# Hybrid decoder layer on eight cores: prologue order, places of w_out slabs and x rows, and when weights are copied to bf16

### What is the reference?

```python
a = rms_norm(h, norm1_g[l])
z = a @ w_in[l]                                             # (B, S, IN_COLS)
q, k, v, u, sv, gates = jnp.split(z, split_points, axis=-1)
q = apply_rope(rms_norm(q...), cos, sin); k = apply_rope(rms_norm(k...), cos, sin)
o = diff_attention(q, k, v, lam)                            # causal, 8 heads
att_branch = (rms_norm(o, subln_g[l]) * (1.0 - lam_init)).reshape(...) @ w_att_out[l]
sgu = spatial_gating(gelu(u), gelu(sv), ...)
sgu_branch = sgu @ w_sgu_out[l]
g_att, g_sgu = jnp.split(jax.nn.sigmoid(gates + b_gate[l]), N_BRANCHES, axis=-1)
h = h + (g_att * att_branch + g_sgu * sgu_branch) @ w_out[l]
c = rms_norm(h, norm2_g[l])
up = causal_dwconv(c @ w_up[l], conv_w[l], conv_b[l])
gate_ff, val_ff = jnp.split(up, 2, axis=-1)
h = h + (gelu(gate_ff) * val_ff) @ w_down[l]
```

### What does the change do?

Three rows of x (n = 0, 1, 2) are loaded into the part of kT that holds the keys of tiles 1 to 3, and tile 0's residual for these rows reads them there. The first three w_out slabs of tile 0 are loaded into the part of vv for later tiles' values, behind tile 0's last woven gs slab, and the ones in it are set again afterwards. The first w_in slab is issued after row 1 has landed and the second after row 3; TensorE transposes rows 0 to 2 before the first v group and row 3 before the second. No copies are made in tile 0; tile 1 makes nine behind its last woven gs slab and two behind its last woven sg slab; tile 2 makes eleven and four. Other copies (ga, gs, at) than before are among them, and tiles 2 and 3 read them.

```diff
+EARLY = 3
+COPIED = (([], []),
+          ([("wo", b) for b in range(8)] + [("v", 0)], [("v", 1), ("v", 2)]),
+          ([("v", 3)] + [("ga", b) for b in (4, 0, 1, 2, 3, 5, 6, 7)] + [("gs", b) for b in (4, 5)], [("at", b) for b in (4, 0, 1, 2)]),
+          ([], []))
+FIRST_ROWS = ((0, 1, 2), (3,), (), ())
...
+        def kept_row(n):
+
+            return kTv[:, :, 512 * (n + 1):512 * (n + 2)].bitcast(F32)
...
         def xrow(kind, n):
-            if kind == "n1" and n in (2, 3):
-                return mg[:, 2048 * (n - 2):2048 * (n - 1)]
+            if kind == "n1" and n < 3:
+                return kept_row(n)
+            if kind == "n1" and n == 3:
+                return mg[:, 2048:4096]
...
+        def slab_source(nm, ti, b):
+
+            copied = any((nm, b) in COPIED[t][0] + COPIED[t][1] for t in range(NTILE) if t < ti or (t == ti and nm == "wo"))
+            if nm == "wo":
+                return (wob_d if copied else w_out_d)[b]
+            if nm == "at":
+                return (wab_d if copied else w_att_d)[b]
+            return (win_bf_d if copied else w_in_d)[first_block[nm] + b]
...
             for b in range(8):
-                plan.append((("wo", ti, b), w_out_d[b] if ti == 0 and b > 4 else wob_d[b], 16, 256))
+                if ti or b >= EARLY:
+                    plan.append((("wo", ti, b), slab_source("wo", ti, b), 16, 256))
...
+        def early_slab(b):
+
+            return vv[:, 130 * 32 * (b + 1):130 * 32 * (b + 1) + 4096]
...
                     for c in range(4):
                         if ti == 0 and b == 0:
-                            transposes("n1", c)
+                            for n in FIRST_ROWS[c]:
+                                transposes("n1", n)
...
-                if n == 1:
-                    e.wait_ge(*C.at(("row", "n1", 3)))
+                if n < 2:
+                    e.wait_ge(*C.at(("row", "n1", 1 + 2 * n)))
...
-                if slab == ("wo", 0, 0):
-                    e.wait_ge(*C.at(("cast", 4)))
-                if slab == ("wo", 1, 0):
-                    e.wait_ge(*C.at(("cast", 11)))
+                if slab[0] == "wo" and slab[2] == 0 and COPIED[slab[1]][1]:
+                    e.wait_ge(*C.at(("copied", slab[1]) + COPIED[slab[1]][1][-1]))
                 e.dma_start(out=wr[:, n % NS, 0:kd * ncol], in_=src).then_inc(*C.up(f"slab{n % NS}", ("slab", slab), 16))
-                if slab[0] in ("gs", "sg") and slab[1] < 2 and slab[2] < 4:
-                    b = slab[2] + (4 if slab[0] == "sg" else 0) + 5 * slab[1]
-                    if b < 8 and (slab[1] or b < 5):
-                        e.dma_start(out=wob_d[b], in_=w_out_d[b]).then_inc(*C.up("bf16_copies", ("cast", b), 16))
-                    elif slab[1] and b < 12:
-                        e.dma_start(out=vb_d[b - 8], in_=w_in_d[b]).then_inc(*C.up("bf16_copies", ("cast", b), 16))
+                ti = slab[1]
+                if slab == ("gs", 0, 3):
+                    e.wait_ge(*C.at("ones"))
+                    for b in range(EARLY):
+                        e.dma_start(out=early_slab(b), in_=w_out_d[b]).then_inc(*C.up(f"early{b}", ("slab", ("wo", 0, b)), 16))
+                if slab[0] in ("gs", "sg") and slab[2] == 3:
+                    for nm, b in COPIED[ti][0 if slab[0] == "gs" else 1]:
+                        to, src = copy_place(nm, b)
+                        e.dma_start(out=to, in_=src).then_inc(*C.up("bf16_copies", ("copied", ti, nm, b), 16))
...
             def res_load(ti, q):
-                for c in range(4):
+                for c in (3,) if ti == 0 else range(4):
...
                         piece = tfs(("res", ti, b // 2, c))[:, 256 * (b % 2):256 * (b % 2) + 256]
-                        e.wait_ge(*C.at(("ld", "res", ti, b // 2, c)))
+                        x_piece = piece
+                        if ti == 0 and c < 3:
+                            x_piece = kept_row(c)[:, b, :]
+                            if b % 2 == 0:
+                                await_slot(e, tfr, ("res", ti, b // 2, c))
+                        else:
+                            e.wait_ge(*C.at(("ld", "res", ti, b // 2, c)))
```

More of the change, by code:

```diff
@@ L138, in build @@
     wob_d = nc.dram_tensor("w_out_bf", [8, 128, 16 * 256], BF16, kind="Internal").ap()
-    vb_d = nc.dram_tensor("w_v_bf", [4, 128, 16 * 256], BF16, kind="Internal").ap()
+    win_bf_d = nc.dram_tensor("w_in_bf", [INC // 256, 128, 16 * 256], BF16, kind="Internal").ap()
+    wab_d = nc.dram_tensor("w_att_bf", [8, 128, 8 * 256], BF16, kind="Internal").ap()
     st = contextlib.ExitStack()
@@ L202, in ptile, with by_heads @@
             return scr[:, 512 * (n % 4):512 * (n % 4 + 1)].bitcast(BF16).rearrange("p (m q) -> p m q", m=2)
+        def kept_row(n):
+            return kTv[:, :, 512 * (n + 1):512 * (n + 2)].bitcast(F32)
+        def by_heads(t):
+            return t.rearrange("p (h x) -> p h x", h=8)
         def xrow(kind, n):
-            if kind == "n1" and n in (2, 3):
-                return mg[:, 2048 * (n - 2):2048 * (n - 1)]
+            if kind == "n1" and n < 3:
+                return kept_row(n)
+            if kind == "n1" and n == 3:
+                return mg[:, 2048:4096]
             return scr[:, 2048 * (n % 2):2048 * (n % 2 + 1)]
@@ L255, in build, with copy_place @@
         plan = []
+        first_block = {"q": 0, "k": 4, "v": 8, "u": 12, "sv": 16, "ga": 20, "gs": 28}
+        def slab_source(nm, ti, b):
[5 more added lines that the diff above has]
+            return (win_bf_d if copied else w_in_d)[first_block[nm] + b]
+        def copy_place(nm, b):
+            if nm == "wo":
+                return wob_d[b], w_out_d[b]
+            if nm == "at":
+                return wab_d[b], w_att_d[b]
+            return win_bf_d[first_block[nm] + b], w_in_d[first_block[nm] + b]
         for ti in range(NTILE):
-            for nm, base in (("v", 2048), ("q", 0), ("k", 1024), ("sv", 4096), ("u", 3072)):
+            for nm in ("v", "q", "k", "sv", "u"):
                 for b in range(4):
-                    plan.append(((nm, ti, b), vb_d[b] if nm == "v" and ti > 1 else w_in_d[base // 256 + b], 16, 256))
+                    plan.append(((nm, ti, b), slab_source(nm, ti, b), 16, 256))
             for jp in range(4):
-                plan.append((("gs", ti, jp), w_in_d[28 + jp], 16, 256))
+                plan.append((("gs", ti, jp), slab_source("gs", ti, jp), 16, 256))
             for jp in range(4):
@@ L264, in build @@
             for jp in MERGE_ORDER:
-                plan.append((("ga", ti, jp), w_in_d[20 + jp], 16, 256))
+                plan.append((("ga", ti, jp), slab_source("ga", ti, jp), 16, 256))
                 if jp >= 4:
-                    plan.append((("gs", ti, jp), w_in_d[28 + jp], 16, 256))
+                    plan.append((("gs", ti, jp), slab_source("gs", ti, jp), 16, 256))
                     plan.append((("sg", ti, jp), w_sgu_d[jp], 8, 256))
-                plan.append((("at", ti, jp), w_att_d[jp], 8, 256))
+                plan.append((("at", ti, jp), slab_source("at", ti, jp), 8, 256))
             for b in range(8):
-                plan.append((("wo", ti, b), w_out_d[b] if ti == 0 and b > 4 else wob_d[b], 16, 256))
+                if ti or b >= EARLY:
+                    plan.append((("wo", ti, b), slab_source("wo", ti, b), 16, 256))
         for tc in range(2):
@@ L280, in build @@
         slab_no = {key: n for n, (key, _, _, _) in enumerate(plan)}
+        def early_slab(b):
+            return vv[:, 130 * 32 * (b + 1):130 * 32 * (b + 1) + 4096]
         def wview(key):
+            if key[0] == "wo" and key[1] == 0 and key[2] < EARLY:
+                return early_slab(key[2]).rearrange("p (k n) -> p k n", k=16)
             n = slab_no[key]
@@ L340, in build @@
                     if ti == 0 and b == 0:
-                        bank_norm("n1", c)
+                        for n in FIRST_ROWS[c]:
+                            bank_norm("n1", n)
                     banks.turn(("v", ti, b, c))
@@ L698, in row_load @@
                 lane = n % 4 if kind == "n1" and n < 4 else n % 2
-                e.dma_start(out=xrow(kind, n), in_=src).then_inc(*C.up(f"ld_row{lane}", ("row", kind, n), 16))
+                e.dma_start(out=xrow(kind, n), in_=by_heads(src) if kind == "n1" and n < 3 else src).then_inc(*C.up(f"ld_row{lane}", ("row", kind, n), 16))
             def res_load(ti, q):
-                for c in range(4):
+                for c in (3,) if ti == 0 else range(4):
                     key = ("res", ti, q, c)
@@ L805, in row_rstd @@
                     e.wait_ge(*C.at(("merged", tile, 7) if kind == "n1" else ("made", "ot", tile, 7)))
-                e.activation(out=stg(kind, n), in_=xrow(kind, n), func=AF.Square, accum_out=col(stt, k)).then_inc(
+                to = by_heads(stg(kind, n)) if kind == "n1" and n < 3 else stg(kind, n)
+                e.activation(out=to, in_=xrow(kind, n), func=AF.Square, accum_out=col(stt, k)).then_inc(
```

(15 more changed lines are left out.)

### What does the profiler show before the change?

How to read it: one execution, slowest core, us unless ns; L and a number is a source line. 1 busy time by engine, 2 the same in 40 slices (tenths; PEclk the granted TensorE clock), 3 DMA queues, 4 the chain that set the end, 5 groups by cost and what they waited for, 6 DMA issues and landing times.

```text
span 3705.9 us, 54129 instructions; the slowest of 8 cores (3692.1 to 3705.9 us)
## 1 busy us (share of the span) xinstructions
PE 3611.3 (97%) x20872; PEld 1896.8 (51%) x20872; DVE 1427.8 (39%) x2165; ACT 1047.3 (28%) x1493; POOL 207.4 (6%) x392
## 2 busy tenths in 40 slices
PE   7989899999999999999999999999999999999999
PEld 4544666548555485554654444444444444444444
DVE  3562343623435234334334444441115555553001
ACT  2531135511565115674212222220102222221000
POOL 0000000000000000000000000000000000000000
PEclk9999999999999999999999999999999999999999
DMA  9898999999844998429964434456655434434564
GB/s 187 143 149 155 231 156 146 153 159 266 144 79 87 158 268 141 77 41 184 239 140 77 83 69 81 79 104 153 147 120 118 87 69 74 86 69 80 119 126 108
DMA packets 98314, 477.10 MB, mean 129 GB/s; under 512 B 11024, under 2 KB 11280, under 8 KB 54672
## 3 DMA queue, kind: packets, MB, share of 16 engines
q0 software_dynamic: 54720, 369.12, 56.7%
q1 hardware_dynamic: 43344, 104.51, 9.1%
HBM read 770.34 MB, written 46.14 MB: 220 GB/s over the span
## 4 chain that ended last, share of the span: by engine, by line
PE 91%; DMA 5%; ACT 1%; DVE 1%; issue 1%; SPq 0%; DVEq 0%; ACTq 0%; POOLq 0%
PE ps L645 33%; PE ps L475 26%; PE ps L660 16%; PE ps L487 10%; PE ps L536 3%; PE ps L523 2%; DMA sb_wr<-w_in 1%; DMA sb_wr<-w_sgu_out 1%; ACT sb_scr L898 1%; DMA sb_tf<-x 1%; DMA h_mid<-sb_tf 1%; DMA sb_scr<-h_mid 1%; PE ps L455 1%; DMA sb_scr<-x 0%; PE ps L462 0%
## 5 line engine op out<-in xcount | busy, mean ns | idle before, releaser
L645 PE MATMUL ps<-sb_kT,sb_wr 128*128 128x512 bf16 x5632 | 1216.1, 379 | 1.4 <-DVE sb_tf L1199 0.8
L645 PEld LDWEIGHTS ps<-sb_kT,sb_wr 128*128 128x128 bf16 x5632 | 550.9, 98 | 665.9 <-issue 2.1
L475 PE MATMUL ps<-sb_aT,sb_wr 128*128 128x512 bf16 x3584 | 824.2, 379 | 4.3 <-ACT sb_tg L832 2.5
L475 PEld LDWEIGHTS ps<-sb_aT,sb_wr 128*128 128x128 bf16 x3584 | 339.0, 98 | 421.5 <-issue 40.3
L940 ACT ACTIVATE sb_scr<-ps,sb_pp 128x1024 f32<-128x1024 f32 x176 | 212.0, 1204 | 1077.4 <-PE ps L645 1077.4
L1211 DVE SCALAR_TENSOR_TENSOR sb_scr<-ps,sb_pp,sb_scr 128x1023 f32<-128x1023 f32 x176 | 225.8, 1283 | 573.3 <-ACT sb_scr L940 573.3
L898 ACT ACTIVATE sb_scr<-ps 128x1024 bf16<-128x1024 f32 (+1 forms) x320 | 276.7, 896 | 96.1 <-PE ps L523 92.3
L487 PE MATMUL ps<-sb_wr,sb_mg 128*128 128x256 bf16 x2048 | 230.3, 275 | 16.6 <-DVE sb_tf L1199 15.9
L1243 DVE TENSOR_TENSOR sb_tf<-ps,sb_tf 128x512 f32<-128x512 f32 x64 | 44.3, 692 | 522.1 <-PE ps L660 522.1
L487 PE MATMUL ps<-sb_wr,sb_aT 128*128 128x256 bf16 x2048 | 231.2, 276 | 7.8 <-DVE sb_aT L966 7.8
L1217 DVE SCALAR_TENSOR_TENSOR sb_scr<-ps,sb_pp,sb_scr 128x1022 f32<-128x1022 f32 x176 | 225.6, 1282 | 12.9 <-DVE sb_carry L1214 0.4
(11 more groups left out here) (137 smaller groups left out, 2527.8 us busy)
## 6 DMA issues: line engine op xcount, KB each, us to landing
sb_wr<-w_in POOLq DMA_DIRECT2D x136, 1024.0 KB, 10.3
sb_wr<-w_up POOLq DMA_DIRECT2D x88, 1024.0 KB, 9.7
sb_wr<-w_down POOLq DMA_DIRECT2D x40, 1024.0 KB, 9.3
sb_wr<-w_out_bf POOLq DMA_DIRECT2D x29, 1024.0 KB, 9.3
sb_wr<-w_sgu_out POOLq DMA_DIRECT2D x32, 512.0 KB, 9.5
sb_wr<-w_att_out POOLq DMA_DIRECT2D x32, 512.0 KB, 9.5
sb_tf<-x SPq DMA_DIRECT2D x64, 256.0 KB, 9.3
h_mid<-sb_tf SPq DMA_DIRECT2D x64, 256.0 KB, 10.8
```

The costliest lines, as they stand in the source:

```text
L475: ins = e.matmul(bank(key), lhsT=wv[:, kc, half * 128:(half + 1) * 128], rhs=src[:, kc, :], start=(kc == 0), stop=(kc == kd - 1))
L645: ins = e.matmul(bank(key), lhsT=wv[:, kc, (jj % 2) * 128:(jj % 2 + 1) * 128], rhs=cTv[:, kc, 512 * h:512 * h + 512], start=(kc == 0), sto ...
```

### What were the times without the change?

| what | value |
|---|---|
| median of 3 runs | 3707.59 us (lowest 3706.52) |
| the profiled execution | 3707.49 us |
| its span on the slowest core (core 1) | 3705.9 us |
| TensorE busy | 3611.3 us (97%) |
| VectorE, ScalarE busy | 1427.8 us, 1047.3 us |
| GpSimd's DMA queue | 369.12 MB, 56.7% of 16 engines' span |
| SyncE's DMA queue | 104.51 MB, 9.1% |
| TensorE idle, 0 to 462 us | 58 us |
| TensorE idle, 2250 to 3706 us | 4 us |

### What did the forecast say?

TensorE, busy 97% of the span, was taken to bound the kernel, so only its idle stretches could be won. Tile 0 -36, tile 3 -3 and two new waits +50 summed to +11 us: 3719 us, range 3664 to 3760.

### Did it help?

New time over old: 1.015, so slower.

| | before | after the change |
|---|---|---|
| median of four runs | 3707.36 us | 3756.39 us |
| ratio, 95% interval | | 1.015 (1.0093 to 1.0207) |
| profiled execution, its span | 3707.49, 3705.9 us | 3754.71, 3753.2 us |
| TensorE busy | 3611.3 us | 3583.8 us |
| GpSimd's DMA queue | 369.12 MB, 56.7% | 381.71 MB, 58.2% |

The account below looks back on a forecast made before the run.

Parts of the forecast that it names:

- The mechanism of the two waits: Tiles 1 and 2: first w_sgu_out slab queues behind nine and eleven copies in an in-order queue; new waits of 25 us each.
- the 710 us in my sum: Tile 1: first w_sgu_out slab lands at 621.6 + 6 + 79 + 3 = 710 us; TensorE wants it at 685.76 us.
- The price of a copy: GpSimd's DMA queue: a copy costs about 8.8 us, from 59 us holding four half slabs and 5.6 MB of copies.
- My case for no loss: Tiles 1 and 2: copies take 6 us, bursts end just before the slab is wanted, tile 0's gain stands alone; 3669 us.
- my case at 10.8 us: Tiles 1 and 2: a copy takes 10.8 us, giving two waits of 35 us or more; 3740 us.
- The gain of tile 0: Tile 0: avoidable loss of 36 us, with waits of 15.4 and 5.4 us, smaller gaps, slower clock and reordered prologue, is won.
- The gain behind tile 2: Tile 3: bf16 slabs may give 3 us.

### Why the prediction missed the size

The change made the kernel 49 us slower (ratio 1.015, 1.0093 to 1.0207). I had forecast 11 us slower, 3719 us. The main cause of the measured outcome is the number of float32 to bf16 weight copies in tiles 1 and 2: on the slowest core TensorE waits 36.5 us and 35.1 us for the first w_sgu_out slab of each, behind nine and eleven copies that take 10.0 and 9.9 us each. The kernel before with only the new copy lists took 3795.05 us against 3710.91 us and had both waits (71.8 us); the kernel after the change with 7 copies in place of 11 in tile 1 and 9 in place of 15 in tile 2 had neither and took 3715.04 us against 3715.94 us.

- **The mechanism of the two waits was right.** I had said that the copies run ahead of the slab in a full queue and that TensorE would wait for the first w_sgu_out slab in both tiles. It does, until 709.04 us and 1196.46 us. That tile 1's slab came at 709 us, close to the 710 us in my sum, is luck: the burst began 12 us earlier than in the sum and took 11 us longer. Not foreseen was how little the place counts: with the same copies spread over eight slabs the waits were 65.1 us in place of 71.5 us and the kernel took 3752.01 us. In tile 1 the queue was full before the change already (98.7%), with seven copies; four more at 10 us are 40 us, and 38.8 us were lost.
- **The price of a copy was mis-sized; this step failed.** I took 8.8 us, from a stretch in which copies and half slabs were mixed and in which I priced the half slabs by the queue's mean. The bursts show 10.0 us (nine copies) and 9.9 us (eleven) on the slowest core and never under 9.1 us on any. That is 11 us more in tile 1 and 12 us more in tile 2, which accounts for the distance between the two waits of 25 us that I forecast and those of 36.5 and 35.1 us. My case for no loss, 6 us a copy in a queue with nothing else in it, is refuted by the same rows, and my case at 10.8 us with two waits of 35 us was the nearer one, at 3740 us. By the Trainium skill, HBM Reference, Specifications (TRN2), a core's share of HBM is about 358 GB/s, which for 3.1 MB read and written is an estimate of 8.8 us; the trace differs, with 10.0 us or 315 GB/s, and the trace decides.
- **What a wait costs beside its length was left out.** This is small: tile 1 lost 38.8 us with its wait of 36.5 us, tile 2 lost 36.0 us with its wait of 35.1 us. The granted clock is 0.50 as TensorE resumes in tile 1 and 0.58 in the next 5 us.
- **The gain of tile 0 was too large by 23 us on the slowest core; this step failed too.** I had put it at 36 us. Against the kernel before, one core is 30.6 us ahead as tile 1's burst begins (603.2 against 633.8 us), but the slowest is only 13.1 us ahead (620.7 us). It has a new wait of 11.6 us in tile 1's q stage: VectorE can't use its buffers until the stores of tile 0's result are out, and the longest of these took 50.1 us in a queue full of slabs. I had priced the waits that would go and none that could come. That the whole change beats the copy lists alone by about 35 us is no proof of the 36 us, since the copy lists alone had made tile 0 slower by 12.9 us.
- **The gain behind tile 2 was too small by 11 us.** I had put it at 3 us. It was 13.9 us; with tile 2's copies left out, 9.9 us of this came back as loss. One part can be named: a wait of 8.2 us for a row of h_mid at 1832.6 us, at the end of tile 3, is in the trace before and not after. The rest was not traced.

On the slowest core the sum was then -13.1 + 38.8 + 36.0 - 13.9 and 0.5 us less between, +47.3 us, where I had -36 + 25 + 25 - 3 = +11 us. The largest single miss, 25 us, is that of the two bursts, and 23 us more are the gain of tile 0 that didn't reach the slowest core; the 11 us of the last term went the other way. That the forecast had the right sign is earned; that it was not further off is in part luck, as two misses of 48 us met one of 11 us.

### What carries over to other kernels?

Before background copies are put on a queue that also feeds the engine, write down how much of the queue's time is free between the last load ahead of them and the first load that is wanted behind them, and divide it by the price of one copy, taken from a stretch with copies alone; where the queue has no time left, as in tile 1 here, four further copies cost their full price (38.8 us), and spreading them out changed little. In this kernel there were 62.8 us in tile 1 and 83.1 us in tile 2 between the issue of the last gate slab and the moment TensorE wanted the w_sgu_out slab; less 9 us for the two slabs and at 10 us a copy that is room for five copies and for seven, and bursts of five and seven made no wait. The copies pay only while they fit: seven in all in tile 1 and nine in tile 2 cost no wait for a w_sgu_out slab, and none at all was worse than too many (3791.80 and 3788.01 us against 3756.39 us). A gain of an early stage is to be forecast and read on the core that ends last, not on any one core.

### What did the runs show of the hardware?

The spread among the cores was not expected. The view of all cores after the change (us from the first to the last instruction, mean granted clock):

```profile
core 0: 3753.2 us, clock 0.987
core 1: 3732.7 us, clock 0.990
core 2: 3746.7 us, clock 0.989
core 3: 3732.8 us, clock 0.990
core 4: 3727.8 us, clock 0.991
core 5: 3747.6 us, clock 0.989
core 6: 3730.3 us, clock 0.991
core 7: 3749.1 us, clock 0.989
```

In each pair, 0 and 1, 2 and 3, 4 and 5, 6 and 7, one core ends 14 to 21 us after the other, and which one it is changes: in another execution cores 0, 3, 4 and 7 were the late ones (3749.5, 3753.1, 3748.2 and 3748.0 us, the others 3731.1 to 3736.2 us). The pattern is not strict: in the remaining two executions some pairs were only 3 to 4 us apart. In the profiled execution before the change the two of a pair were 1 to 11 us apart, in further ones of that kernel up to 17.0 us. The late core falls behind mostly before tile 1's burst begins: by then 17.5, 7.3, 13.6 and 13.0 us of the 20.5, 13.9, 19.8 and 18.8 us are there. The late cores also see the dearer copies, 9.8 to 10.0 us each in tile 1 against 9.1 to 9.5 us on their neighbours. The DMA view of core 0 from 430 to 500 us shows the queue and the slower group of its stores there:

```profile
q0 software_dynamic: 1376, 10.01, 89.1%
...
h_mid<-sb_tf SPq DMA_DIRECT2D x8, 256.0 KB, 38.5
```

Over 400 to 520 us its sixteen stores took 20.7 us in the median and up to 50.1 us; on core 1 they took 11.0 us in the median and up to 40.6 us, and no engine waited for one. In core 0's chain of waits (start us, us, what) the longest piece is this store; VectorE goes on at 492.24 us when it is out:

```profile
451.32 40.82 DMA h_mid<-sb_tf
...
492.24 0.76 DVE sb_tf L1036
```

The timelines of VectorE and TensorE add a second such wait, with which TensorE's wait ends:

```profile
492.24 0.75 DVE L1036 SCALAR_TENSOR_TENSOR sb_tf<-ps,sb_sc,sb_cs 128x512 f32<-128x512 f32 x1 [5.87 <-DMA h_mid<-sb_tf]
...
502.96 0.75 DVE L1032 SCALAR_TENSOR_TENSOR sb_tf<-ps,sb_sc,sb_cs 128x512 f32<-128x512 f32 x1 [8.31 <-DMA h_mid<-sb_tf]
...
503.85 0.59 PE L509 MATMUL ps<-sb_scr,sb_cm 128*128 128x512 bf16 x1 [11.55 <-DVE sb_tf L1032]
```

The Trainium skill, HBM Reference, Specifications (TRN2), says that the two cores of a pair share one domain's bandwidth. The pairing of the late cores in the profiled execution agrees with that. That the core which comes second to a stretch of full DMA waits longer for this reason is argued and not shown: no run made one core of a pair idle, and none took the stores away.

TensorE's granted clock fell in both waits: it was 0.50 in 705 to 710 us, 0.58 in 710 to 715 us and 1.00 in 715 to 720 us, after an idle time of 36.5 us, and 0.50 in 1195 to 1200 us, 0.77 in 1200 to 1205 us and 1.00 in 1205 to 1210 us, after one of 35.1 us.
